# Two of the five mixes of the attention maps go to GpSimd in the last pass of a one-core transformer layer

## The chip, the cores and the metric

The kernel runs on one NeuronCore of a Trainium2 chip. The metric is the device time of one launch in microseconds (us); less is better. The core has TensorE (PE, with its weight loads as PEld), VectorE (DVE), ScalarE (ACT), GpSimd (POOL) and the queue of SyncE (SP), which issues the DMAs. Engines run on their own and meet at semaphores.

## The reference, cut to what matters

One layer of a diffusion backbone: 2048 sample tokens and 128 prompt tokens, width 1024. Six heads of differential attention, each with two score maps over 256 cached and 2048 new keys (2304 in all), then an output projection, a router, and 16 experts of a SwiGLU mixer. The part around the change is this:

```python
def diff_attn_block(q, k, v, lam):
    s = einsum('bqhnd,bkhnd->bnhqk', q, k) * (1.0 / sqrt(HEAD_DIM))
    a = softmax(s, axis=-1)
    a = a[:, 0] - lam * a[:, 1]
    return einsum('bhqk,bkhv->bqhv', a, v)
```

The kernel keeps the two maps unnormalised, as exponentials e0 and e1 (each 128 queries x 2304 keys, f32). It forms e0 + coef * e1, where coef is -lam * sum(e0) / sum(e1) for each query, and divides by sum(e0) after the product with v.

## The kernel before, in words

`stage_heads` runs a first pass of projections and then a pass for each head, h = 1 to 6 (`H`). A pass has 17 steps (i = 0 to 16), one for each tile of 128 queries. A step computes the exponentials of its own tile (its front: scores, maxima, exp) and finishes the attention of the tile before it (its back: mix, turn, product with v, norm, save). The order on each engine is written out by hand, in one function per engine; semaphores carry the dependences (`Event`).

The last pass (h = 6) has no projection for a next head. Its steps 1 to 16 are the "late" ones (`late(s)`), with an order of their own (`late_body` on PE, ACT and DVE; on POOL the common `body`). In such a step s, with p the step before:

- PE: scores of map 0, first group of 1024 keys; `turn(p, 4)`; the other two groups (1024 and 256 keys); `weighted(p, 3)` and `weighted(p, 4)`; `modulation_half`; scores of map 1, first group, which waits for the exponentials of map 0; `turn(s, 0)` and `turn(s, 1)`; the other two groups; `weighted(s, 0)`, `turn(s, 2)`, `weighted(s, 1)`, `weighted(s, 2)`, `turn_out(p)`, `turn(s, 3)`. A `turn(s, n)` transposes the blocks of piece n of the mixed map (piece 0 has two blocks of 128 keys, pieces 1 to 4 have four) and waits for the mix of that piece. `weighted(s, n)` multiplies the transposed piece by v.
- DVE: three maxima of map 0 (L1648) and `negate`; `evacuate(p)`, `coefficient(s)`; `mix(s, 0)`, `mix(s, 1)` (L1641); `mean_square(p)`; `mix(s, 2)`; three maxima of map 1 and `negate`; `normal_out(p)` (L1725), `mix(s, 3)`, `mix(s, 4)`, `first_sums`, `split_out(p)`.
- ACT: exponentials (L1232), copies of the transposed pieces (L1216), the square sum of the output tile.
- POOL: the reciprocal root of the output norm (`orr`, L1570), and in eight of the steps (i = 4 to 11) the low part of one k block of the output projection's weights, in four pieces of 128x256 (L1576).

A mix is one DVE instruction, in place:

```python
nc.vector.scalar_tensor_tensor(a, b, coef[:], a, ALU.mult, ALU.add)
```

Maxima read the scores in PSUM; mixes read both maps in SBUF and write the first. Steps 1 to 15 work on sample tiles with a sample front; step 16 has the prompt's small front and the back of the last sample tile. `last_body` (PE, ACT and DVE) ends the stage and begins the output projection.

The functions that the diff touches:

Of the kernel before, what the change touches and what calls it, by code (L numbers as in the profile page):

```python
# [20 lines left out]
F32 = mybir.dt.float32  # L21
# [3 lines left out]
ALU = mybir.AluOpType  # L25
# [3 lines left out]
P = 128  # L29
D = 1024  # L30
# [7 lines left out]
H = 6  # L38
# [64 lines left out]
def previous(s):  # L103

    if s.j is not None:
        return Slot(s.h, None, s.j, s.odd - 1, s.first)
    if s.i:
        return Slot(s.h, s.i - 1)
    return Slot(s.h - 1, NS) if s.h else None


def late(s):


    return s.h == H and not s.zero
# [43 lines left out]
SPLIT_FROM, LOWS, KS_AHEAD = 4, 4, 6  # L159
# [25 lines left out]
def stage_heads(nc, g, io, outs, held):  # L185
# [8 lines left out]
    with ExitStack() as ctx:  # L194
# [8 lines left out]
        def sem(name):  # L203
            sems.append(held.enter_context(nc.semaphore(name)))
            return sems[-1]
# [3 lines left out]
        def event(name, per, par=None):  # L209
            return Event(sem(name), per, par, (nc.sync, sync_passed))  # L210
# [34 lines left out]
        e = sb("e", [P, 2, 2, KEYS])  # L245
# [121 lines left out]
        def on_back(n_s, n_p):  # L367
            return lambda h, i, front, back, qkv, kq: {"sample": n_s, "prompt": n_p, None: 0}[back]
# [12 lines left out]

        l0_steps, coef_done = event("l0_steps", on_front(3, 3)), event("coef_done", on_back(1, 1))
        l1_steps = event("l1_steps", lambda h, i, front, back, qkv, kq: (2 if h == H and back == "sample" else 1) if back else 0)
        mixed = event("mixed", on_back(5, 1))
        aT_ready, pv_part = event("aT_ready", on_back(5, 1)), event("pv_part", on_back(5, 1))
        aT_act = event("aT_act", lambda h, i, front, back, qkv, kq: {"sample": 5 if h == H else 4, "prompt": 1, None: 0}[back])
        aT_dve = event("aT_dve", lambda h, i, front, back, qkv, kq: 1 if back == "sample" and h < H else 0)
# [11 lines left out]

        c_in, b_in, g1_in, c_packed, c_silu = (sem(n) for n in ("c_in", "b_in", "g1_in", "c_packed", "c_silu"))  # L400
        slab_in = [sem(f"slab_in{q}") for q in range(4)]
        ada_done, mod_done, a_row, picked = (sem(n) for n in ("ada_done", "mod_done", "a_row", "picked"))
        rows_ready, rows_copied, pads_zero = sem("rows_ready"), sem("rows_copied"), sem("pads_zero")
        rows_p_ready, rows_p_copied = sem("rows_p_ready"), sem("rows_p_copied")
        side_in, side_hi, side_lo = sem("side_in"), sem("side_hi"), sem("side_lo")
# [40 lines left out]
        def piece_of(s):  # L446

            return s.i - PIECES_FROM

        def split_of(s):  # L450

            return s.i - SPLIT_FROM if s.h == H and SPLIT_FROM <= s.i < SPLIT_FROM + KD else None
# [347 lines left out]
        def _(pe):  # L800
# [52 lines left out]
            def turn(s, n):  # L853

                blocks = TGROUPS[n] if s.back == "sample" else [0]
                src = e[:, s.prev_par, 0] if s.back == "sample" else ep[:, 0]
                mixed.wait(pe, s, n + 1)
                if s.j is None and s.i == 2 and n == 0 and s.h < H:
                    pe.wait_ge(past_copied, s.h + 1)
                if n == 0 and s.h == 1 and s.j is None and s.i in (1, 2, 4):  # L860
                    pe.wait_ge(catp_hi, NS + s.i // 2)
                    pe.wait_ge(catp_lo, NS + s.i // 2)
                if n == 0:
                    kq_copied.wait(pe, s)
                    o_lo.wait(pe, previous(s) if late(previous(s)) else s)
                    aT_act.wait(pe, s)
                    aT_dve.wait(pe, s)
                elif n >= 2:
                    aT_act.wait(pe, s, n - 1)
                for m, b in enumerate(blocks):  # L870
                    mm = nc.tensor.transpose(ps_t[:, n % 2, m * P:m * P + P], src[:, b * P:b * P + P], g.ident[:])  # L871
                mm.then_inc(aT_ready.sem, 1)
# [316 lines left out]
                modulation(i)  # L1189
            pe.wait_ge(picked, 3)  # L1190
            for half in range(2):
                pe.wait_ge(a_row, half + 1)
                spread_rows(0, half)
            modulation(2)
            pe.wait_ge(mod_done, 3)
# [310 lines left out]
        def _(pool):  # L1506
# [41 lines left out]
            def first_pass(s):  # L1548
# [5 lines left out]
                if s.i + 3 < NT:  # L1554
                    rsqrt_rows(s.i + 3)

            def body(s):
                if s.h == H - 1 and s.j is None and s.i == 2:
                    qkv_ready.wait(pool, s)
                    nc.gpsimd.memset(w_lent[:, 4096:6144], 0.0).then_inc(blk_zero, 1)  # L1560
                if s.h == H - 1 and s.j is None and s.i == NS - 1:
                    pool.wait_ge(past_ready, H)
                    nc.gpsimd.memset(scT_wide, 0.0).then_inc(blk_zero, 1)
                if s.kq:
                    rsqrt_kq(s)
                    rotate(s)
                if s.back:
                    oms_done.wait(pool, s, 1)
                    on_done.wait(pool, s)
                    nc.gpsimd.tensor_tensor(orr[:], oms[:], g.nhalf[:, 0:1], ALU.pow).then_inc(orr_done.sem, 1)  # L1570
                if split_of(s) is not None:
                    k = split_of(s)
                    pool.wait_ge(side_hi, 1 + k + 1)
                    for n in range(LOWS):
                        sl = slice(D // LOWS * n, D // LOWS * (n + 1))
                        nc.gpsimd.tensor_tensor(g.wo[1][k][:, sl], wo_raw[k][:, sl],  # L1576
                                                g.wo[0][k][:, sl].bitcast(F32), ALU.subtract).then_inc(side_lo, 1)
                if s.kq:
                    low_kq(s)

# [21 lines left out]
        def _(dve):  # L1602
# [11 lines left out]
            def coefficient(s):  # L1614

                l0_steps.wait(dve, s)
                over = rl[:, s.prev_par, 1:2]
                if s.back == "sample":
                    sums = [l3[:, s.prev_par, 1, n:n + 1] for n in range(3)]
                    if s.h == H:  # L1620
                        exp_done.wait(dve, s, -1)
                        nc.vector.tensor_scalar(l1[:], sums[0], sums[1], None, ALU.add).then_inc(l1_steps.sem, 1)
                        l1_steps.wait(dve, s, 1)
                        sums = [l1[:], sums[2]]
                    exp_done.wait(dve, s)
                    nc.vector.tensor_scalar(ratio[:], sums[0], sums[1], over, ALU.add, ALU.mult).then_inc(l1_steps.sem, 1)
                else:
                    exp_done.wait(dve, s)
                    nc.vector.tensor_scalar(ratio[:], l3p[:, 1, 0:1], over, None, ALU.mult).then_inc(l1_steps.sem, 1)
                l1_steps.wait(dve, s, 2 if s.h == H and s.back == "sample" else 1)  # L1630
                mixed.wait(dve, s)
                nc.vector.reciprocal(coef[:], ratio[:]).then_inc(coef_done.sem, 1)
                coef_done.wait(dve, s, 1)

            def mix(s, n):
                if s.back == "sample":
                    lo, hi = TGROUPS[n][0] * P, (TGROUPS[n][-1] + 1) * P
                    a, b = e[:, s.prev_par, 0, lo:hi], e[:, s.prev_par, 1, lo:hi]
                else:
                    a, b = ep[:, 0, :], ep[:, 1, :]  # L1640
                nc.vector.scalar_tensor_tensor(a, b, coef[:], a, ALU.mult, ALU.add).then_inc(mixed.sem, 1)  # L1641

            def maximum(s, c, n):
# [272 lines left out]
            def late_body(s):  # L1916

                p = previous(s)
                if not late(p):
                    coefficient(s)  # L1920
                    mix(s, 0)
                    mix(s, 1)
                for n in range(len(groups_of(s))):
                    maximum(s, 0, n)
                    if n == 1:
                        fold(s, 0)
                negate(s, 0)
                if late(p):
                    if s.front == "sample":
                        evacuate(p)  # L1930
                    coefficient(s)
                    mix(s, 0)
                    mix(s, 1)
                    mean_square(p)
                mix(s, 2)
                for n in range(len(groups_of(s))):
                    maximum(s, 1, n)
                    if n == 1:
                        fold(s, 1)
                negate(s, 1)  # L1940
                if late(p) and s.front == "sample":
                    normal_out(p)
                mix(s, 3)
                mix(s, 4)
                first_sums(s)
                if late(p) and s.front == "sample":
                    split_out(p)
                elif late(p):
                    low_out(p)
                if s.j is None and s.i == NS:  # L1950
                    add_bias(s)
# [88 lines left out]
            for i in range(2):  # L2040
                mod_rows(i)
                half = slice(512 * i, 512 * i + 512)
                dve.wait_ge(g1_in, 16)
                dve.wait_ge(mod_done, i + 1)
                nc.vector.tensor_tensor(g1row[:, half], mod[:, D + 512 * i:D + 512 * i + 512], g1row[:, half],
                                        ALU.mult).then_inc(a_row, 1)
            means(0)
            scale_first()
            mod_rows(2)
# [1517 lines left out]
```

## Time and profile before

| what | value |
|---|---|
| time, median of 3 runs | 3191.5 us (3190.7 to 3194.81) |
| the profiled execution: its own time | 3190.09 us |
| its span in the trace | 3188.3 us |
| PE busy over the span | 3087.2 us, 97% |
| DVE busy over the span | 2240.1 us, 70% |
| ACT busy | 1610.0 us, 50% |
| POOL busy | 699.5 us, 22% |
| stretch 1505.10 to 1657.50 us (steps of the last pass): busy PE, DVE, ACT, POOL | 147.99, 144.65, 111.85, 35.06 us of 152.40 |
| length of one such step | 12.17 us |
| granted clock of TensorE there | 1.00 |

The last pass lies at about 1494 to 1692 us of the span; the experts follow from about 1957 us to the end. Steps can be counted by any instruction that comes once in each, such as `orr` on POOL: its starts at 1568.28, 1580.45, 1592.63, 1604.78 are 12.17 us apart. "PE busy" runs from a matmul's start to its modelled end, so that neighbouring matmuls overlap.

### The profile page before, as it was taken

Reading aid. Unit: us, or ns where it says so; the run is one execution under the profiler, and the core shown is the slowest. Engines: PE = TensorE matmul, PEld = TensorE weight load, DVE = VectorE, ACT = ScalarE, POOL = GpSimd, SP = SyncE. Lnnn points to the kernel's source line nnn. Section 1 sums busy time; section 2 is a strip of 40 time slices with the busy share of each in tenths; the row PEclk is TensorE's granted clock in tenths of the full one; section 3 lists DMA queues with packets and bytes.
Section 4 is the critical chain, followed back from the end, with each engine's and each line's share of the span. In section 5 each row is a group of like instructions: output and inputs, shape, how many; then the busy total and the mean of one; then the engine's idle time right before and its main releaser. Section 6 shows DMA issues by size and latency. Waiting matters only on the chain. (4 is left out here: it accounts for less than half of the span.)

```text
span 3188.3 us, 67290 instructions
## 1 busy us (share of the span) xinstructions
PE 3087.2 (97%) x22490; PEld 2802.0 (88%) x22490; DVE 2240.1 (70%) x3957; ACT 1610.0 (50%) x3561; POOL 699.5 (22%) x902
## 2 busy tenths in 40 slices
PE   7989999999999999998999997999999999999999
PEld 5989989998998998997887876999999999989998
DVE  5888878888887887887994557555555555555554
ACT  4656666666666665665772225343334333333332
POOL 2532233333333333332220002111111111111111
PEclk9999999999999999999999997999999999999999
DMA  8754444335335335343435556565555555555664
GB/s 294 259 198 123 127 131 143 118 120 157 118 116 157 121 117 161 120 131 131 126 122 191 202 180 211 191 201 192 185 185 185 185 185 185 185 185 186 198 201 131
DMA packets 341255, 530.37 MB, mean 166 GB/s; under 512 B 29690, under 2 KB 256250, under 8 KB 325882
## 3 DMA queue, kind: packets, MB, share of 16 engines
q1 hardware_dynamic: 330956, 493.47, 47.1%
q0 software_dynamic: 10160, 35.13, 4.4%
q8 instruction: 77, 1.26, 0.2%
q14 instruction: 62, 0.51, 0.0%
HBM read 439.10 MB, written 88.64 MB: 166 GB/s over the span
## 5 line engine op out<-in xcount | busy, mean ns | idle before, releaser
L3212 PE MATMUL ps_gu<-xT,e_w 128*128 128x272 f32 x6144 | 775.9, 288 | 0.2 <-DVE xT L3410 0.2
L3212 PEld LDWEIGHTS ps_gu<-xT,e_w 128*128 128x128 f32 x6144 | 772.1, 188 | 1.6 <-issue 0.3
L1232 ACT ACTIVATE e<-ps_s,negm 128x1024 f32<-128x1024 f32 (+2 forms) x416 | 474.2, 1145 | 241.6 <-DVE negm L1663 200.7
L1648 DVE TENSOR_REDUCE mx<-ps_s 128x1 f32<-128x1024 f32 (+3 forms) x428 | 526.4, 1233 | 66.6 <-PE ps_s L849 62.6
L849 PE MATMUL ps_s<-kT,qT 128*128 128x512 f32 (+1 forms) x1920 | 478.2, 386 | 14.2 <-ACT e L1232 13.0
L3399 DVE TENSOR_TENSOR e_w<-e_raw,e_w 128x2048 fp32r<-128x2048 f32 x126 | 288.5, 2290 | 207.6 <-ACT e_w L3270 207.6
L849 PEld LDWEIGHTS ps_s<-kT,qT 128*128 128x128 f32 x1920 | 341.8, 190 | 86.8 <-ACT e L1232 29.4
L926 PE MATMUL ps_m<-w,hT 128*128 128x384 f32 x2040 | 391.4, 339 | 3.9 <-DVE o L1715 3.9
L891 PE MATMUL ps_m<-v,aT 128*128 128x128 f32 x2816 | 367.7, 277 | 1.9 <-ACT aT L1216 1.9
L926 PEld LDWEIGHTS ps_m<-w,hT 128*128 128x128 f32 x2040 | 348.7, 188 | 5.4 <-issue 5.4
L891 PEld LDWEIGHTS ps_m<-v,aT 128*128 128x128 f32 x2816 | 337.4, 191 | 6.1 <-ACT aT L1216 3.7
L1641 DVE SCALAR_TENSOR_TENSOR e<-e,coef 128x512 f32<-128x512 f32 (+1 forms) x480 | 310.0, 693 | 3.4
L1216 ACT COPY aT<-ps_t 128x512 f32<-128x512 f32 (+2 forms) x406 | 214.4, 533 | 159.4 <-PE ps_t L871 154.8
L3270 ACT CAST e_w<-e_raw 128x2048 fp32r<-128x2048 f32 x126 | 239.9, 1904 | 100.0 <-PE ps_gu L3180 66.7
L871 PE MATMUL ps_t<-ident,e 128*128 128x128 f32 x1728 | 253.5, 274 | 5.6 <-DVE e L1641 5.6
L1510 POOL TENSOR_TENSOR r<-ms,nhalf 128x4 f32<-128x4 f32 x102 | 121.4, 1190 | 480.4 <-ACT ms L1245 480.4
L871 PEld LDWEIGHTS ps_t<-ident,e 128*128 128x128 f32 x1728 | 202.2, 141 | 26.8 <-DVE e L1641 12.0
L3180 PE MATMUL ps_gu<-e_w,hid 128*128 128x512 f32 x768 | 193.4, 401 | 0.0
L3399 DVE TENSOR_TENSOR e_w<-e_raw_more,e_w 128x2048 fp32r<-128x2048 f32 x64 | 146.6, 2291 | 64.8 <-ACT e_w L3270 64.8
L3180 PE MATMUL ps_d<-e_w,hid 128*128 128x512 f32 x768 | 191.7, 399 | 0.0
L3299 ACT CAST hid<-e_h 128x544 fp32r<-128x544 f32 x64 | 41.4, 647 | 296.8 <-DVE e_h L3458 296.8
L3098 POOL DMA_INDIRECT y_prompt<-e_y,i_cur x15 | 34.3, 2288 | 645.9 <-issue 602.7
(442 smaller groups left out, 4193.2 us busy)
## 6 DMA issues: line engine op xcount, KB each, us to landing
hT<-hT_d SPq DMA_DIRECT2D x85, 1024.0 KB, 5.3
e_raw<-w_gate SPq DMA_DIRECT2D x48, 1024.0 KB, 5.2
e_raw<-w_up SPq DMA_DIRECT2D x48, 1024.0 KB, 7.5
e_raw<-w_down SPq DMA_DIRECT2D x32, 1024.0 KB, 14.6
e_raw_more<-w_down SPq DMA_DIRECT2D x32, 1024.0 KB, 7.9
tab<-tabs_d SPq DMA_DIRECT2D x85, 256.0 KB, 2.7
hT_d<-hT SPq DMA_DIRECT2D x17, 1024.0 KB, 3.9
w_lent<-w_ada SPq DMA_DIRECT2D x16, 1024.0 KB, 5.5
```

The lines of the kernel that those rows point to most:

```text
L849: mm = nc.tensor.matmul(ps_s[:, at + x - lo:at + y - lo], lhs, keys, start=(half == 0), stop=(half == 1))
L871: mm = nc.tensor.transpose(ps_t[:, n % 2, m * P:m * P + P], src[:, b * P:b * P + P], g.ident[:])
L891: mm = nc.tensor.matmul(ps_m[:, 0:P], turned[:, m * P:m * P + P], vals, start=(b == 0), stop=(b == last))
L926: mm = nc.tensor.matmul(projected(s), hT[:, s.par, a, k, :], w[:, s.h % 2, b, k, :], start=(k == 0 and a + b == 0), stop=(k == KD - 1 and ...
L1216: nc.scalar.copy(aT[:, n % 2, 0:w_], ps_t[:, n % 2, 0:w_]).then_inc(aT_act.sem, 1)
L1232: nc.scalar.activation(out, src, ACT.Exp, bias=negm[:, s.par, c:c + 1], scale=HD ** -0.5, accum_out=acc).then_inc(exp_done.sem, 1)
L1641: nc.vector.scalar_tensor_tensor(a, b, coef[:], a, ALU.mult, ALU.add).then_inc(mixed.sem, 1)
L1648: nc.vector.tensor_reduce(mx[:, c, n:n + 1], ps_s[:, at:at + hi - lo], AX, ALU.max).then_inc(mx_part.sem, 1)
L3180: mm = nc.tensor.matmul(y_at(half, m), hid[:, b, 4 * part + k, at:at + P], w_view(s, a)[:, k, :], start=(part == 0 and k == 0 and a + b == 0),
L3212: mm = nc.tensor.matmul(ps_gu[:, 2 * (s % 2) + f, 0:SLOTS], w_view(s, a)[:, k, f * P:f * P + P], xT[:, b, k, :], start=(k == 0 and a + b = ...
L3270: nc.scalar.copy(w[:, s % RING, 0, :], raw_at(s)).then_inc(w_hi, 1)
L3399: nc.vector.tensor_tensor(w[:, s % RING, 1, :], raw_at(s), w[:, s % RING, 0, :].bitcast(F32), ALU.subtract).then_inc(w_lo, 1)
```

## The change

In the late steps, mixes 2 and 4 (the third and fifth) go from DVE to GpSimd, where each is two instructions: a product, in place in e1, by coef broadcast along the row, and a sum into e0. PE's `turn(s, 2)` and `turn(s, 4)` wait for a new event, `mixed_pool`; DVE waits for it before it writes coef again. GpSimd's late steps get an order of their own (`late_body`): `mix(s, 2)`, `orr` for step p, `mix(s, 4)`, then the low weight parts of step p, which so come one step later (steps 5 to 12). Elsewhere `orr` stays where it was, and so that no semaphore more is used, `a_row` is merged into `picked` at the kernel's start.

```diff
-        mixed = event("mixed", on_back(5, 1))
+        def on_late(n_late, n_s, n_p):
+            return lambda h, i, front, back, qkv, kq: {"sample": n_late if h == H else n_s, "prompt": n_p, None: 0}[back]
+
+        mixed, mixed_pool = event("mixed", on_late(3, 5, 1)), event("mixed_pool", on_late(4, 0, 0))
...
+        def on_pool(s, n):
+
+            return late(s) and n in (2, 4)
...
-                mixed.wait(pe, s, n + 1)
+                if on_pool(s, n):
+                    mixed_pool.wait(pe, s, n)
+                else:
+                    mixed.wait(pe, s, min(n, 2) + 1 if late(s) else n + 1)
...
+            def mix(s, n):
+                if n == 2:
+                    exp_done.wait(pool, s)
+                    coef_done.wait(pool, s, 1)
+                a, b = mix_operands(s, n)
+                width = a.shape[-1]
+                nc.gpsimd.tensor_tensor(b, b, coef[:].broadcast_to([P, width]), ALU.mult).then_inc(mixed_pool.sem, 1)
+                mixed_pool.wait(pool, s, n - 1)
+                nc.gpsimd.tensor_tensor(a, a, b, ALU.add).then_inc(mixed_pool.sem, 1)
...
+            def late_body(s):
+
+                p = previous(s)
+                mix(s, 2)
+                if late(p):
+                    rsqrt_out(p)
+                mix(s, 4)
+                if split_of(p) is not None:
+                    low_out_weight(split_of(p))
...
                 mixed.wait(dve, s)
+                if late(s):
+                    mixed_pool.wait(dve, s)
                 nc.vector.reciprocal(coef[:], ratio[:]).then_inc(coef_done.sem, 1)
...
                     mean_square(p)
-                mix(s, 2)
...
                 mix(s, 3)
-                mix(s, 4)
                 first_sums(s)
```

## Rows read from the trace of the kernel before

**Rows 1.** Waits over 1500 to 1680 us: engine, line, releaser, total us, times, longest
```profile
PE ps_s L849 <- ACT e L1232: 4.8, 14, 0.3
```
**Rows 2.** Timeline of DVE, one step: start us, us, engine, line, operation, count
```profile
1591.14 0.17 DVE L1632 RECIPROCAL coef<-ratio 128x1 f32<-128x1 f32 x1
1591.34 0.48 DVE L1641 SCALAR_TENSOR_TENSOR e<-e,coef 128x256 f32<-128x256 f32 x1
...
1591.74 0.74 DVE L1641 SCALAR_TENSOR_TENSOR e<-e,coef 128x512 f32<-128x512 f32 x1
...
1592.46 0.74 DVE L1641 SCALAR_TENSOR_TENSOR e<-e,coef 128x512 f32<-128x512 f32 x1
1593.13 2.56 DVE L1648 TENSOR_REDUCE mx<-ps_s 128x1 f32<-128x1024 f32 x2
...
1596.43 0.28 DVE L1725 TENSOR_SCALAR on<-o,orr 128x128 f32<-128x128 f32 x1
1596.62 0.74 DVE L1641 SCALAR_TENSOR_TENSOR e<-e,coef 128x512 f32<-128x512 f32 x1
```
**Rows 3.** Timeline of PE, the same step
```profile
1591.65 1.19 PE L849 MATMUL ps_s<-kT,qT 128*128 128x512 f32 x4 [0.33 <-ACT e L1232]
1592.68 0.82 PE L871 MATMUL ps_t<-ident,e 128*128 128x128 f32 x6
1593.25 1.40 PE L849 MATMUL ps_s<-kT,qT 128*128 128x512 f32 x6
...
1594.93 0.60 PE L871 MATMUL ps_t<-ident,e 128*128 128x128 f32 x4
...
1597.42 0.66 PE L871 MATMUL ps_t<-ident,e 128*128 128x128 f32 x4
```
**Rows 4.** Timeline of PE and DVE in the pass's first late step, and DVE's pair at 1654 us
```profile
1500.58 1.16 PE L849 MATMUL ps_s<-kT,qT 128*128 128x512 f32 x4
...
1501.78 2.58 DVE L1648 TENSOR_REDUCE mx<-ps_s 128x1 f32<-128x1024 f32 x2 [0.74 <-PE ps_s L849]
...
1654.24 2.35 DVE L1648 TENSOR_REDUCE mx<-ps_s 128x1 f32<-128x1024 f32 x2
```
**Rows 5.** Groups of GpSimd by shape: count, then busy us, mean ns of one
```profile
L2779 POOL TENSOR_TENSOR h_prompt<-h_prompt,mod_rows_p 128x512 f32<-128x512 f32 x2 | 2.5, 1270 | 1.8 <-DVE bound L2691 1.8
```
**Rows 6.** Timeline of POOL in a late step with low weight parts
```profile
1580.45 0.99 POOL L1570 TENSOR_TENSOR orr<-oms,nhalf 128x1 f32<-128x1 f32 x1 [8.40 <-DVE oms L1720]
1581.41 2.80 POOL L1576 TENSOR_TENSOR w_raw_rounded<-w_raw,w 128x256 fp32r<-128x256 f32 x4
```
**Rows 7.** Timeline of DVE and POOL where the two meet in SBUF; last, one GpSimd line's durations
```profile
1580.23 0.14 DVE L1720 TENSOR_SCALAR oms<-oss 128x1 f32<-128x1 f32 x1
1580.29 0.74 DVE L1641 SCALAR_TENSOR_TENSOR e<-e,coef 128x512 f32<-128x512 f32 x1
...
1468.43 0.74 POOL L1541 TENSOR_TENSOR parts<-rot,parts 128x256 fp32r<-128x256 f32 x1
1468.50 0.75 DVE L1725 TENSOR_SCALAR on<-o,orr 128x128 f32<-128x128 f32 x1 [0.59 <-POOL orr L1570]
...
287.11 1.41 DVE L1641 SCALAR_TENSOR_TENSOR e<-e,coef 128x512 f32<-128x512 f32 x2
287.81 1.57 POOL L1510 TENSOR_TENSOR r<-ms,nhalf 128x4 f32<-128x4 f32 x1 [5.26 <-ACT ms L1245]
...
478.89 1.41 DVE L1641 SCALAR_TENSOR_TENSOR e<-e,coef 128x512 f32<-128x512 f32 x2
479.19 1.31 POOL L1510 TENSOR_TENSOR r<-ms,nhalf 128x4 f32<-128x4 f32 x1 [5.21 <-ACT ms L1245]
...
L1570 POOL TENSOR_TENSOR orr<-oms,nhalf x102: 550/557/998, 231.1 to 1688.4; 128x1 f32<-128x1 f32 x102
```
**Rows 8.** Timeline of PE in step 16, the last of the pass
```profile
1676.17 0.66 PE L871 MATMUL ps_t<-ident,e 128*128 128x128 f32 x4 [0.22 <-DVE e L1641]
```

## What the change was expected to do

> **What bounds the kernel now.** I read the page first: PE is busy for 97% of the span and DVE for 70%, but that is a mean over stages. The change touches only the last pass over the heads, so I took the waits, the groups of instructions and the timelines of that stretch. There PE is busy for 147.99 us of 152.40 and DVE for 144.65 (the table), so both look full, and the question is which of them waits for the other. The waits name one real hole on PE: the scores of map 1 wait for the exponentials of map 0, 4.8 us in 14 times [rows 1], 0.33 us in each step of 12.17 us [rows 3]. That hole is behind a latency (maxima, then exp), and no mix stands in it.
>
> Does DVE's load delay anything else? A maximum can start about 1.20 us after the first matmul of its group: in the first late step, where DVE stood idle, PE starts at 1500.58 and DVE at 1501.78 [rows 4]. In a steady step PE starts the first group of map 1 at 1591.65 and the second at 1593.25 [rows 3], so the two maxima may start at 1592.85 and 1594.45. DVE starts the first at 1593.13, 0.28 us late, because `mix(s, 2)` stands ahead of it [rows 2]. But the pair then takes 2.56 us, where a pair that waits for nothing takes 2.35 [rows 4]: the second maximum waits some 0.2 us for PE, and ends at 1595.69, which is 1594.45 plus one maximum of 1.22. So DVE's lateness is eaten by the next wait for PE. The pair of map 0 takes 2.57 to 2.58 us in the same way. DVE is busy for 95% of the stretch and yet not what sets the step. What sets it is PE's own stream, in a ring with the maxima and the exponentials.
>
> **What the change takes away.** Two DVE mixes of 0.74 us in each late step, at a pitch of 0.66 to 0.67 [rows 2]: 1.33 us of DVE time. `mix(s, 2)` is covered by the 0.28 us of lateness and the following wait for PE. `mix(s, 4)` stands ahead of the next step's first maximum; that maximum also waits for PE, for its pair is of the slow kind. I count the gain as nothing. The most it could be is the two holes in which DVE has a hand at all, some 0.3 us and 0.2 us a step.
>
> **What it adds on GpSimd.** The trace has GpSimd additions and products of 128x512 f32 at 1.27 us [rows 5], the same size as a mix, so a mix is 2 x 1.27 plus a lag. The lag from a DVE result to GpSimd is 0.08 us: `oms` ends at 1580.37 and `orr` starts at 1580.45 [rows 7]; I take it for GpSimd's own wait too. The broadcast of coef has no row; below, it could save one operand's read, above, I know of no reason for more than the 1.27. I take 1.27. A step on GpSimd is then 4 x 1.27 + 0.16 for the mixes, 0.55 for `orr` [rows 7] and in eight steps 2.80 for the low parts [rows 6]: 8.6 us of 12.17. It fits, and the low parts are needed only behind the pass. If GpSimd ran undisturbed, mix 2 would be ready at 1591.39 + 2.62 = 1594.01, for a `turn(s, 2)` at 1594.93 [rows 3].
>
> **What the two engines do to each other.** It does not run undisturbed [rows 7]. (a) `orr`, a single column, takes 0.55 us alone and 0.99 in the late steps. There `mix(s, 2)` has started 0.16 us ahead of it and ends at 1581.03; `orr` ends 0.41 us later. So GpSimd stood still until the DVE mix was done, and 0.14 us of its start-up was hidden. (b) The other way round: `normal_out` on DVE, 0.28 us when alone [rows 2], takes 0.75 us where a GpSimd subtraction started 0.07 us ahead of it. That ends at 1469.17, `normal_out` at 1469.25. So DVE stands still too, with 0.20 us hidden. (c) Who goes first in a run of mixes? In the first case the last mix of a run starts at 287.77 (its pair started at 287.11, pitch 0.66), GpSimd's `r` at 287.81: `r` ends 0.86 us after that mix. A lead of 0.04 us is enough for DVE. In the second case `r` starts at 479.19 during a mix that ends at 479.64, with one more mix right behind. `r` ends at 480.50, which is 479.64 + 0.86, not the end of the last mix (480.30) + 0.86. So a waiting GpSimd gets in between two mixes that follow each other. There its read was of four elements; the new one is of 512 from two operands.
>
> The Trainium skill says the same (SBUF — State Buffer, "Who interferes with whom"): a DVE operation with two SBUF inputs, or in a two-port mode, and a GpSimd operation that reads SBUF exclude each other for the whole instruction, and the first to start wins. By that rule and with no row the outcome would be the one below; the trace agrees, with 0.99 and 0.75 us for 0.55 and 0.28.
>
> **The sum for a steady step**, on the times of rows 2 and 3. coef is ready at 1591.31. `mix(s, 0)` starts at 1591.34, GpSimd's product asks at 1591.39 and is second. It goes on at 1591.82 and ends at 1591.82 + 1.27 - 0.14 = 1592.95. `mix(s, 1)`, which asked at 1591.74, stands still and ends at 1592.95 + 0.74 - 0.20 = 1593.49, 1.01 us later than now. `turn(s, 1)` is due behind the two transposes of `turn(s, 0)` at 1592.68 + 0.19 = 1592.87 and goes at 1593.55: PE loses **0.68 us**. Behind it the second group of scores, its maximum, `negate` and `normal_out` all come 0.68 us later. GpSimd's sum waits for mix 1 and ends at 1593.49 + 1.13 = 1594.62, in time for `turn(s, 2)` at 1595.61. Then `orr` to 1595.25, the product of mix 4 to 1596.5, its sum from 1596.57 to 1597.84. `normal_out` asks at 1596.43 + 0.68 = 1597.11, in the middle of that sum, and ends at 1597.92; `mix(s, 3)` follows from 1597.84 to 1598.58, and `turn(s, 3)` goes at 1598.64 in place of 1597.42 + 0.68 = 1598.10: **0.54 us** more. DVE then has 1.1 us of small work and is in time for the next maxima. `turn(s, 4)` comes a step later, with over 1 us to spare.
>
> In the eight steps with low parts the first of them asks at about 1597.81, `mix(s, 3)` at 1597.84. If GpSimd goes first, mix 3 ends 0.47 us later. It is too near to call; I take half, 0.24.
>
> Steps 2 to 15 are 14: 14 x (0.68 + 0.54) = 17.1. Low parts: 8 x 0.24 = 1.9 (0 to 3.8). Step 1 costs nothing: its mixes run far ahead of their turns. In step 16 PE already waits for DVE's mix 1 [rows 8], so the whole 1.01 counts, and 0.54 behind it: 1.6. Sum 20.6 us. The profiled execution took 3190.09 us, with a span of 3188.3, and would give 3210.7; the median of the runs is 1.4 higher, so I forecast **3212 us**. If only the first collision happened it would be 14 x 0.68 + 1.0 = 10.5 us (3202); with all low parts ahead, 22.5 (3214). The later weight parts and the merged semaphore cost nothing: GpSimd ends its last low part in step 12, four steps before PE reads it.
>
> **The rivals.**
> - DVE keeps its turn through both mixes (12%). For it: mix 1 starts 0.08 us before mix 0 ends [rows 2], leaving perhaps no gap; against: case (c). The product then ends at 1592.48 + 1.13 = 1593.61, the sum at 1594.96, `turn(s, 2)` is 0.1 late, and `normal_out` and mix 3 lose about 0.1: 14 x 0.2 + 1.5 for step 16 = 4 us, 3196.
> - GpSimd's product gets in ahead of mix 0 (11%). Against: DVE's lag behind coef is 0.03, GpSimd's 0.08. Then product, mix 0, sum, mix 1 alternate: mix 1 ends at about 1594.55, `turn(s, 1)` is 1.73 late, and the low parts meet `normal_out` and mix 3 in eight steps, about 1 us each: 14 x 1.73 + 8 + 1.7 = 34 us, 3225.
> - The collisions don't matter (13%): the wide mixes and additions share SBUF well, unlike the narrow ones. Only step 16 loses, as mix 2 then comes 0.5 us late: 3192.
> - Faster (6%): DVE is what sets the step after all, because its lateness of 0.28 us at the maxima and the 0.33 us hole on PE shrink together. This decides if the second maximum of map 1 starts earlier than now against PE's scores. At most 14 x 0.6 = 8 us: 3183.
> - The forecast itself: 58%.
>
> **How the numbers follow.** Leaving out the undisturbed and the faster case (19%), the range goes from just below the first rival to just above the second: 3195 to 3226. A change of 0.2%, 6.4 us, is about what a measurement of this kernel can tell. Slower by more: the forecast (58%, its own range is 3202 to 3215), GpSimd first, and a small part of the first rival: 0.71. Within it: 0.23. Faster: 0.06.
>
> **What would show it.** In the profile after: a DVE mix of 128x512 in the late steps that takes well over its 0.74 us, about 1.7 for mix 1; `normal_out` at 0.8 there; the GpSimd product at 1.55 us in place of 1.27; PE idle about 0.7 us before `turn(s, 1)` and 0.5 before `turn(s, 3)` with DVE named; the step at 13.4 to 13.9 us in place of 12.17. I am wrong if the step stays within 0.3 us of 12.17, or if DVE's mixes keep their 0.74 us while GpSimd's operations take the whole delay.

## The result and the profile after

The changed kernel takes 3206.89 us, the median of 6 runs (3203.9 to 3209.48), against 3191.1 us for the kernel before in the same session (6 runs, 3190.08 to 3194.81). The ratio is 1.0047, with a 95% interval of 1.0037 to 1.0058: slower by 15.8 us. The profiled execution took 3207.18 us, with a span of 3205.5 us.

The first line of the page gives busy time, share and instruction count of each engine:

```profile
PE 3092.6 (96%) x22490; PEld 2804.7 (87%) x22490; DVE 2239.1 (70%) x3925; ACT 1611.0 (50%) x3561; POOL 778.2 (24%) x966
```

DVE has 32 mixes of 512 columns less than before and yet is busy for 2239.1 us, where it was 2240.1. The groups of the last pass by shape (1490 to 1700 us; count, then busy us, mean ns of one, idle time before) show why:

```profile
L1582 POOL TENSOR_TENSOR e<-e 128x512 f32<-128x512 f32 x32 | 46.0, 1438 | 2.5
L1684 DVE SCALAR_TENSOR_TENSOR e<-e,coef 128x512 f32<-128x512 f32 x32 | 40.8, 1275 | 0.0
...
L1580 POOL TENSOR_TENSOR e<-e,coef 128x512 f32<-128x512 f32 x32 | 37.0, 1156 | 92.2 <-DVE coef L1679 87.7 <-ACT e L1249 4.5
...
L1768 DVE TENSOR_SCALAR on<-o,orr 128x128 f32<-128x128 f32 x14 | 6.2, 443 | 0.0
```

A mix of 512 columns that stays on DVE now takes 1275 ns in the mean, against 740 [rows 2]. Where one of them stands still behind GpSimd (shown by the experiments below), the time counts as busy. A reader who looks only at shares sees an engine as full as before, and no wait beside it. The timeline of DVE in one step shows which mixes are long (start, duration, line, operation, idle time before it in brackets):

```profile
1600.32 0.17 DVE L1679 RECIPROCAL coef<-ratio 128x1 f32<-128x1 f32 x1
1600.52 1.93 DVE L1684 SCALAR_TENSOR_TENSOR e<-e,coef 128x256 f32<-128x256 f32 x2
...
1602.44 1.21 DVE L1691 TENSOR_REDUCE mx<-ps_s 128x1 f32<-128x1024 f32 x1
...
1606.10 0.44 DVE L1768 TENSOR_SCALAR on<-o,orr 128x128 f32<-128x128 f32 x1
1606.46 1.23 DVE L1684 SCALAR_TENSOR_TENSOR e<-e,coef 128x512 f32<-128x512 f32 x1
```

GpSimd in the same step:

```profile
1600.63 1.28 POOL L1580 TENSOR_TENSOR e<-e,coef 128x512 f32<-128x512 f32 x1 [4.18 <-DVE coef L1679]
1601.98 1.61 POOL L1582 TENSOR_TENSOR e<-e 128x512 f32<-128x512 f32 x1
1603.54 0.56 POOL L1587 TENSOR_TENSOR orr<-oms,nhalf 128x1 f32<-128x1 f32 x1
1604.06 1.05 POOL L1580 TENSOR_TENSOR e<-e,coef 128x512 f32<-128x512 f32 x1
1605.18 1.27 POOL L1582 TENSOR_TENSOR e<-e 128x512 f32<-128x512 f32 x1
1606.41 3.25 POOL L1593 TENSOR_TENSOR w_raw_rounded<-w_raw,w 128x256 fp32r<-128x256 f32 x4
```

And PE:

```profile
1601.87 0.38 PE L888 MATMUL ps_t<-ident,e 128*128 128x128 f32 x2
1602.51 0.66 PE L888 MATMUL ps_t<-ident,e 128*128 128x128 f32 x4 [0.26 <-DVE e L1684]
...
1607.74 0.66 PE L888 MATMUL ps_t<-ident,e 128*128 128x128 f32 x4 [0.59 <-DVE e L1684]
```

The first two mixes take 1.93 us where they took 1.15 (0.48 + 0.74, overlapping by some 0.08) [rows 2]. The product of mix 2 asked 0.11 us behind mix 0, waited for its end and went ahead of mix 1. `turn(s, 1)` starts 0.64 us behind the start of `turn(s, 0)`. Before, the two formed one row of six, a transpose every 0.11 us [rows 3], so it started 0.22 us behind: 0.42 us are lost there. (PE's idle time in brackets counts from the modelled end of the matmul before, so it shows only 0.26.) At the other end of the step the first low weight part asks at 1606.41, 0.05 us ahead of mix 3 (1606.46), and mix 3 takes 1.23 us. The waits over 1490 to 1700 us (total us, times, longest) have a name now that before had only a small share:

```profile
PEld ps_t L888 <- DVE e L1684: 18.0, 30, 1.2
PE ps_t L888 <- DVE e L1684: 10.3, 24, 1.0
...
PE ps_s L863 <- ACT e L1249: 4.7, 14, 0.3
```

The hole on PE at the scores of map 1 is unchanged: 4.7 us in 14 times, 4.8 before [rows 1]. In a step without low parts, mix 3 keeps its time:

```profile
1527.69 0.43 DVE L1768 TENSOR_SCALAR on<-o,orr 128x128 f32<-128x128 f32 x1
1528.05 0.74 DVE L1684 SCALAR_TENSOR_TENSOR e<-e,coef 128x512 f32<-128x512 f32 x1
```

**Where the time is.** From one `coef` to the next, a step took 12.17 us before. Now the steps without low parts take 12.74 (+0.57; the sixth of them, from step 15 to step 16 with its small front, went from 10.58 to 11.06) and the eight with low parts 13.23 (+1.06): 6 x 0.57 + 8 x 1.06 = 11.9 us; from the `coef` of step 2 to that of step 16 the two traces read 168.80 and 180.89, a difference of 12.1. The last interval, from the `coef` of the last sample tile to the one behind it, grew from 9.24 to 11.61: 2.4. The interval of step 1 grew from 18.55 to 19.26: 0.7. Sum 15.2 us, against 15.8 between the medians. The spans differ by 17.2; 2.5 us of that stood between the two traces before the first late mix, and the change doesn't touch that part. Single traces differ by some microseconds outside the pass: from its end to the end of the kernel the twelve traces of this case take 1500.9 to 1504.9 us. So differences of 2 us between kernels rest on the step lengths more than on the totals.

The last interval has a second cost in it. Before, PE waited for DVE twice there, for 0.63 us and for 0.22 [rows 8]:

```profile
1675.50 0.44 PE L871 MATMUL ps_t<-ident,e 128*128 128x128 f32 x2 [0.63 <-DVE e L1641]
...
1677.55 2.00 PE L891 MATMUL ps_m<-v,aT 128*128 128x128 f32 x16
```

PE's timeline in the changed kernel, then two stretches with their granted clock in the last column but two (busy us of each engine before it):

```profile
1692.24 0.66 PE L888 MATMUL ps_t<-ident,e 128*128 128x128 f32 x4 [1.01 <-DVE e L1684]
...
1694.32 2.89 PE L908 MATMUL ps_m<-v,aT 128*128 128x128 f32 x16
1697.04 0.27 PE L984 MATMUL ps_s<-ident,on 128*128 128x128 f32 x1
```

```profile
1693.00:1695.00 2.00, 2.00 (x12) 2.00 (x11) 1.31 (x4) 1.22 (x3) 2.00 (x3) 0.50 0.00 0
1695.00:1697.00 2.00, 2.00 (x14) 2.00 (x14) 0.00 (x0) 0.54 (x3) 1.54 (x2) 0.68 0.03 8
```

The first wait is as before (0.62 us), the second has grown from 0.22 to 1.01. Behind them PE was granted 0.50, the 1.2 GHz level, for the two microseconds of the first row and a part of the second (0.68 in the mean), and the 16 products with v took 2.89 us; they took 2.00 before.

### The profile page after: what moved, and what is told of

Its sections match the earlier page's. It is cut to its first block and busy times, and to the rows that moved or that the text cites. A ratio compares the mean times of both kernels' runs of the same rounds, so it can differ in the third digit from the quotient of the medians.

```text
span 3205.5 us, 67338 instructions
## 1 busy us (share of the span) xinstructions
PE 3092.6 (96%) x22490; PEld 2804.7 (87%) x22490; DVE 2239.1 (70%) x3925; ACT 1611.0 (50%) x3561; POOL 778.2 (24%) x966
## 5 line engine op out<-in xcount | busy, mean ns | idle before, releaser
L888 PE MATMUL ps_t<-ident,e 128*128 128x128 f32 x1728 | 256.4, 274 | 15.8 <-DVE e L1684 15.1
```

## The experiments

Ten kernels ran, in three groups that each shared runs of the kernel before: it stood at 3191.08 us beside experiments 1 to 4, at 3190.6 beside 5 to 7 and at 3191.73 beside 8 to 10. Edits are against the changed kernel unless said otherwise. "Step" is the distance between two `coef` instructions in the steady part.

**1. GpSimd's product behind DVE's mix 1.**

```diff
                     coef_done.wait(pool, s, 1)
+                    mixed.wait(pool, s, 2)
```

> The changed kernel, with one more wait: GpSimd's product for mix 2 waits until DVE has ended mix 1. Theory (the two engines exclude each other in SBUF): mix 1 on DVE is back at 0.74 us, turn(s, 1) no longer waits, GpSimd's sum ends about 3.6 us after coef, just when turn(s, 2) is due (3.62), and the product of mix 4 comes so late that normal_out meets it only briefly. Step 12.2 to 12.3 us in place of 12.74 and 13.23; time about 3194, up to 3205 if GpSimd's sum gets in ahead of mix 3. Rival (GpSimd is simply slow and PE waits for its results): its results come later still, so the time is above the changed kernel's 3206.9, about 3212.

Measured: 3196.15 us, ratio 1.0017 (1.0008 to 1.0026). Steps of 12.18 us, but two at 13.47 and 13.20. One wait takes most of the loss away, though GpSimd's mix 2 starts later. Of the 5.1 us left, the two long steps have 2.3 and the last interval 2.07 (11.31 where it was 9.24). The two long steps are decided by a hair. DVE's mix 3 and GpSimd's sum of mix 4, in a step of 12.18 and in the one of 13.47:

```profile
1597.29 0.75 DVE L1685 SCALAR_TENSOR_TENSOR e<-e,coef 128x512 f32<-128x512 f32 x1
1609.50 1.82 DVE L1685 SCALAR_TENSOR_TENSOR e<-e,coef 128x512 f32<-128x512 f32 x1
```

```profile
1597.33 1.86 POOL L1583 TENSOR_TENSOR e<-e 128x512 f32<-128x512 f32 x1
1609.51 1.27 POOL L1583 TENSOR_TENSOR e<-e 128x512 f32<-128x512 f32 x1
```

With a lead of 0.04 us DVE goes first and GpSimd stands still, at no cost to PE. With 0.01 GpSimd goes first, mix 3 takes 1.82 us, and PE's `turn(s, 3)` waits:

```profile
1611.38 0.66 PE L888 MATMUL ps_t<-ident,e 128*128 128x128 f32 x4 [0.81 <-DVE e L1685]
```

The step of 13.20 has the same meeting, and 1.0 us is what it costs. The other 0.3 us of the step of 13.47 are something else: nearly every kernel here has one step that is 0.2 to 0.3 us longer than its neighbours (12.46 in the kernel before, 12.45 in experiment 2, 13.52 in the changed kernel), and it is left out of the step lengths below.

**2. Also the sum of mix 4 behind DVE's mix 3.**

```diff
                     coef_done.wait(pool, s, 1)
+                    mixed.wait(pool, s, 2)
...
                 mixed_pool.wait(pool, s, n - 1)
+                if n == 4:
+                    mixed.wait(pool, s, 3)
                 nc.gpsimd.tensor_tensor(a, a, b, ALU.add).then_inc(mixed_pool.sem, 1)
```

> As the run before, and GpSimd's sum of mix 4 (with the low weight parts behind it) also waits until DVE has ended mix 3. No GpSimd operation then meets a DVE operation with two SBUF inputs. Theory: every DVE mix at 0.74 us, step 12.17 to 12.25 us in all steps, time 3190 to 3194: the loss is gone, and nothing is gained, since DVE did not set the step before either. Rival one (slow GpSimd): above 3206.9. Rival two (DVE's relief of 1.33 us a step is worth something once the collisions are gone): step under 12.0, time under 3188.

Measured: 3193.12 us, ratio 1.0008 (0.9999 to 1.0017). Steps are 12.17 to 12.19 us but for one, and in them all DVE mixes of 512 columns take 0.74 or 0.75. What is left is the last interval, 11.31 us where it was 9.24: 2.07 us, as much as the whole difference of 2.0 between the medians. There PE waits for GpSimd itself, at the granted clock of 1.00:

```profile
1679.58 0.66 PE L888 MATMUL ps_t<-ident,e 128*128 128x128 f32 x4 [1.77 <-POOL e L1585]
```

**3. A bystander: all five mixes on DVE, and GpSimd does the same four operations on a scratch tile that nobody reads.**

```diff
-            return late(s) and n in (2, 4)
+            return False
...
-                a, b = mix_operands(s, n)
-                width = a.shape[-1]
+                a = b = parts[:].rearrange("p a b c -> p (a b c)")
+                width = 4 * P
```

(with `mix(s, 2)` and `mix(s, 4)` back in DVE's order and `mixed` at five again)

> All five mixes on DVE as before, and GpSimd does the same four operations in a late step, but on a scratch tile that nobody reads; no engine waits for their results (only the next coef does, long after). Theory (exclusion): DVE's mixes 1 and 2 stand still behind GpSimd's product and sum, the maxima of map 1 come 1.7 us late; with the low parts mixes 3 and 4 as well. Step about 13.9 us without and 15 us with low parts, time about 3226 (3215 to 3235), slower than the changed kernel. Rival (the loss is PE's wait for GpSimd's results): no change, 3191.

Measured: 3217.32 us, ratio 1.0083 (1.0068 to 1.0099). Nobody reads the scratch tile, and `orr`, the one result of GpSimd that DVE needs within a step, is there 2.6 us before `normal_out` starts. Yet the steps take 13.45 us, and 14.2 with low parts. DVE, then GpSimd:

```profile
1589.95 1.93 DVE L1685 SCALAR_TENSOR_TENSOR e<-e,coef 128x256 f32<-128x256 f32 x2
1591.87 1.46 DVE L1685 SCALAR_TENSOR_TENSOR e<-e,coef 128x512 f32<-128x512 f32 x1
...
1596.55 2.36 DVE L1685 SCALAR_TENSOR_TENSOR e<-e,coef 128x512 f32<-128x512 f32 x2
```

```profile
1590.05 1.29 POOL L1581 TENSOR_TENSOR parts<-parts,coef 128x512 f32<-128x512 f32 x1 [4.74 <-issue]
1591.41 1.37 POOL L1583 TENSOR_TENSOR parts<-parts 128x512 f32<-128x512 f32 x1
...
1594.82 1.04 POOL L1583 TENSOR_TENSOR parts<-parts 128x512 f32<-128x512 f32 x1
1595.82 3.69 POOL L1594 TENSOR_TENSOR w_raw_rounded<-w_raw,w 128x256 fp32r<-128x256 f32 x4
```

The pair of mixes takes 1.93 us, as in the changed kernel, and each further mix that GpSimd meets is long too. So what holds DVE is that both engines work in SBUF at once, not waiting for a result. The size was expected too large, 3226 in a range of 3215 to 3235; here the sum on one tile takes 1.04 us alone, not 1.27.

**4. The relief by itself: the kernel before with mixes 2 and 4 of the late steps left out on every engine** (their part of the mixed map stays e0, so it computes less).

```diff
-                mix(s, 2)
...
-                mix(s, 4)
```

> The kernel before, with mixes 2 and 4 of the late steps left out on every engine (that part of the attention maps stays unmixed). It shows what DVE's relief is worth at most. Theory (PE's stream with the maxima and exponentials sets the step): step 12.1 to 12.17 us, 3189.5 to 3192. Rival (DVE sets the step): 15 steps less up to 0.6 us, about 3183.

Measured: 3191.3 us, ratio 1.0000 (0.9991 to 1.0009), steps 12.17. DVE's maxima now wait for PE (the last row is a pair):

```profile
1593.15 1.23 DVE L1648 TENSOR_REDUCE mx<-ps_s 128x1 f32<-128x1024 f32 x1 [0.34 <-PE ps_s L849]
1594.73 1.23 DVE L1648 TENSOR_REDUCE mx<-ps_s 128x1 f32<-128x1024 f32 x1 [0.36 <-PE ps_s L849]
...
1599.37 2.59 DVE L1648 TENSOR_REDUCE mx<-ps_s 128x1 f32<-128x1024 f32 x2 [0.56 <-PE ps_s L849]
```

The 1.33 us of DVE time a step that the change sets free buy nothing, even if nobody has to do them.

**5. The low weight parts behind DVE's mix 3.**

```diff
                 if split_of(p) is not None:
+                    mixed.wait(pool, s, 3)
                     low_out_weight(split_of(p))
```

> The changed kernel, with one more wait: the low weight parts start only when DVE has ended mix 3. Theory: in the changed kernel the first low part gets in ahead of mix 3 in eight steps and costs 0.49 us each. Here all late steps take 12.74 us, mix 3 takes 0.74 us in all, time 3.9 us less than the changed kernel: about 3203. Rival (those steps are longer because GpSimd has more to do): the wait makes it worse, 13.3 us and more.

Measured: 3202.02 us, ratio 1.0035 (1.0022 to 1.0048). All steps but one take 12.72 to 12.76 us. The extra 0.49 us of the eight steps was the low parts ahead of mix 3: 8 x 0.49 = 3.9 us, and the ratio falls by 0.0012, 3.8 us. The two ratios' intervals overlap, so it is the steps of the trace that show it. This trace also has step 16 with the same waits, 0.63 and 1.01 us:

```profile
1690.58 0.66 PE L888 MATMUL ps_t<-ident,e 128*128 128x128 f32 x4 [1.01 <-DVE e L1685]
...
1693.57 1.16 PE L908 MATMUL ps_m<-v,aT 128*128 128x128 f32 x8 [0.31 <-ACT aT L1233]
1694.57 0.27 PE L984 MATMUL ps_s<-ident,on 128*128 128x128 f32 x1
```

```profile
1691.00:1693.00 2.00, 1.97 (x19) 1.78 (x16) 1.65 (x4) 0.94 (x3) 2.00 (x3) 1.00 0.00 0
```

Here the granted clock stays at 1.00. `turn(s, 1)` to `turn_out` takes 3.99 us where the changed kernel has 4.80, and the last interval 10.80 where it has 11.61. So of the 2.4 us of step 16, 1.56 are waits and 0.81 the clock in that one execution.

The waits have three parts. `turn(s, 1)` starts 2.18 us behind `coef` where it was 1.40: 0.78 us, DVE's mix 1. `turn(s, 2)` starts 1.13 us behind it where it was 0.94: 0.19 us, for GpSimd's sum of mix 2. And from there to `turn_out` it is 2.86 us for 2.28: 0.58 us. There PE waits for ACT's copy of piece 2, and ACT does the output norm of step 16 ahead of that copy and waits for `orr`, which on GpSimd now stands behind mix 2:

```profile
1692.65 0.40 ACT L1285 ACTIVATE on<-o,orr 128x128 f32<-128x128 f32 x1 [0.78 <-POOL orr L1587]
```

**6. The product reads two full operands: e1 x e0 in place of e1 x coef** (the two pieces then hold other values).

```diff
-                nc.gpsimd.tensor_tensor(b, b, coef[:].broadcast_to([P, width]), ALU.mult).then_inc(mixed_pool.sem, 1)
+                nc.gpsimd.tensor_tensor(b, b, a, ALU.mult).then_inc(mixed_pool.sem, 1)
```

> The changed kernel, with GpSimd's product taken of the two maps (e1 times e0) in place of e1 times coef, so that it reads two operands of 512 columns; that output differs. Theory: the product then takes the 1.27 us that the prediction had taken for it, in place of 1.03, DVE's mix 1 stands still 0.24 us longer and everything behind on GpSimd comes 0.24 to 0.48 us later. normal_out then meets the sum of mix 4 for longer and mix 3 behind it. Step 13.3 us or so without and 13.7 with low parts, time 3212 to 3218. Rival (the broadcast costs or saves nothing): 3206.9.

Measured: 3215.32 us, ratio 1.0075 (1.0058 to 1.0092); steps 13.23 and 13.70. The product takes 1.27 us alone, and the difference reaches DVE in full (the pair of mixes takes 2.19 us for 1.93):

```profile
1590.72 2.19 DVE L1684 SCALAR_TENSOR_TENSOR e<-e,coef 128x256 f32<-128x256 f32 x2
...
1596.55 0.68 DVE L1768 TENSOR_SCALAR on<-o,orr 128x128 f32<-128x128 f32 x1
1597.15 1.23 DVE L1684 SCALAR_TENSOR_TENSOR e<-e,coef 128x512 f32<-128x512 f32 x1
```

```profile
1590.83 1.53 POOL L1580 TENSOR_TENSOR e<-e 128x512 f32<-128x512 f32 x1 [4.21 <-DVE coef L1679]
...
1594.53 1.27 POOL L1580 TENSOR_TENSOR e<-e 128x512 f32<-128x512 f32 x1
```

**7. The mixes of step 16 all on DVE.**

```diff
-            return late(s) and n in (2, 4)
+            return late(s) and s.i < NS and n in (2, 4)
```

(with the orders of DVE and GpSimd and the counts of both events to match)

> The changed kernel, with all five mixes of step 16 (the last of the pass) on DVE. In the changed kernel that step costs 0.78 us for mix 1 and about 1.6 us while TensorE's granted clock is at its lower level behind the longer idle time. Theory: both go, 2.4 us less than the changed kernel, about 3204.5, and the granted clock stays at 1.00 through 12 us behind the last coef. Rival (the clock falls there anyhow): only 0.8 us less.

Measured: 3203.21 us, ratio 1.0041 (1.0027 to 1.0055). The last interval is 9.25 us, as before, and the 16 products with v take 2.00 us again. By the intervals that is 2.36 us less than the changed kernel, by the ratios 1.9. The split that was expected, 0.78 us and about 1.6, was wrong: the waits are 1.56 and the clock 0.81 (experiment 5).

**8 and 9. One mix alone on GpSimd: only mix 4, then only mix 2.**

```diff
-            return late(s) and n in (2, 4)
+            return late(s) and n == 4
```

> The changed kernel with mix 2 back on DVE; only mix 4 stays on GpSimd, behind orr, and the low weight parts behind it. My theory (what counts is when GpSimd asks): orr starts 1.5 us behind coef and is held by mix 2 of DVE, the product follows 2.5 us behind coef at 1.03 us and the sum at 1.28, both under DVE's maxima in PSUM, and end 4.8 us behind coef, ahead of normal_out at 5.3: steps without low parts stay at 12.17 us. With low parts these run from 4.8 to 7.6 us behind coef and meet normal_out and mix 3: up to 0.7 us in each of 8 steps. Together some 3195 to 3198 us. Rival, that each GpSimd mix costs alike wherever it stands: half of the loss of the changed kernel, 8 us, spread over all 14 steps (12.5 us each), 3199 us.

```diff
-            return late(s) and n in (2, 4)
+            return late(s) and n == 2
```

> The changed kernel with mix 4 back on DVE behind mix 3; only mix 2 stays on GpSimd. My theory: its product still gets in between mix 0 and mix 1, so DVE's pair takes 1.93 us for 1.15, PE's turn(s, 1) waits 0.45 us more in every step (12.62 us), the sum runs under the maxima. The low weight parts now stand from 3.8 to 6.6 us behind coef and meet mix 3 at 5.9 us in 8 steps for up to 0.5 us. Step 1 0.7 us and step 16 some 2 us. Together 3200 to 3204 us. Rival, that each GpSimd mix costs alike wherever it stands: 3199 us, with both this kernel and the one that keeps only mix 4 at 12.5 us a step.

Measured: mix 4 alone 3193.74 us, ratio 1.0008 (0.9999 to 1.0017); mix 2 alone 3203.41 us, ratio 1.0038 (1.0024 to 1.0051). The steps:

| kernel | step without low parts | with low parts |
|---|---|---|
| before | 12.17 | 12.17 |
| mix 4 alone | 12.17 | 12.62 |
| mix 2 alone | 12.65 | 13.13 |
| both (the change) | 12.74 | 13.23 |

Two instructions of the same kind and size cost 0.48 us a step in one place and nothing in the other. With mix 4 alone GpSimd works while DVE reads PSUM for its maxima:

```profile
1522.12 0.98 POOL L1587 TENSOR_TENSOR orr<-oms,nhalf 128x1 f32<-128x1 f32 x1 [8.80 <-DVE oms L1762]
1523.08 1.03 POOL L1580 TENSOR_TENSOR e<-e,coef 128x512 f32<-128x512 f32 x1
1524.19 1.27 POOL L1582 TENSOR_TENSOR e<-e 128x512 f32<-128x512 f32 x1
```

The sum ends at 1525.46, and `normal_out` comes at 1525.92 with its 0.28 us. The rival of a price that does not depend on the place is out. The low parts cost 0.45 to 0.49 us in each of the three kernels that have them near `normal_out` and mix 3. For mix 4 alone 3195 to 3198 us was expected, and the median lies below it. By its steps the loss is 8 x 0.45 = 3.6 us, by the medians 2.0; the interval of the ratio, up to 5.4 us, holds both.

**10. Both waits of experiment 2, and step 16 on DVE.**

```diff
                     coef_done.wait(pool, s, 1)
+                    mixed.wait(pool, s, 2)
...
+                if n == 4:
+                    mixed.wait(pool, s, 3)
                 nc.gpsimd.tensor_tensor(a, a, b, ALU.add).then_inc(mixed_pool.sem, 1)
...
-            return late(s) and n in (2, 4)
+            return late(s) and s.i < NS and n in (2, 4)
```

> The changed kernel with both waits of the spaced version (GpSimd's product of mix 2 behind DVE's mix 1, its sum of mix 4 behind DVE's mix 3) and with the mixes of step 16 all on DVE. My theory: the loss is the sum of the meetings in steps 1 to 15 and of step 16, and nothing else, so it is gone: every step 12.17 us, the gap from coef to the next coef in step 16 at 9.25 us as before, the time within 0.1% of the kernel before (3189 to 3193 us). Rival, that the two instructions for one, the wider semaphore or the later weight parts cost something by themselves: 2 us or more remain. Rival, that the relief of DVE is worth something once the meetings are gone: under 3188 us.

Measured: 3190.37 us, ratio 0.9996 (0.9987 to 1.0005); steps 12.18, the last interval 9.25. The loss is gone and nothing is won: thirty mixes run on GpSimd for free. With experiment 4, in which nobody does these mixes and the time is the same, it follows, to the 0.1% of the intervals, that no other place for them beats the kernel before: DVE's load doesn't set the step.

## Why the prediction was right

The forecast was 3212 us, its own range 3202 to 3215; measured 3206.89. The mechanism is the one named; the sum was too large by its second and first terms, and its term for step 16 is right by luck.

- **The relief counts nothing.** Right: experiment 4, ratio 1.0000. The faster rival, with up to 8 us, is out.
- **The product goes between mix 0 and mix 1.** Right, in every step. Predicted was a mix 1 that ends 1.01 us later and a PE that loses 0.68. Measured 1.93 us for 1.15 on the pair, and steps longer by 0.48 where only this happens (only mix 2 on GpSimd). The mis-sized term is the product: "the broadcast of coef has no row ... I take 1.27", and it takes 1.03. With 1.27 (experiment 6) the pair takes 2.19, 1.04 us more, as worked out. Over 14 steps this term is 6.7 us where 9.5 was in the sum.
- **`normal_out` and mix 3 meet the sum of mix 4: 0.54.** The order came out otherwise. The sum ended just as mix 3 asked, and mix 3 kept 0.74 us; only `normal_out` was held, 0.43 us for 0.28. The second mix adds 0.09 us a step (12.65 to 12.74), not 0.54. It is the same error: two products 0.24 us shorter bring GpSimd through earlier, and the meeting is mostly missed. With the longer product the steps take 13.23, 1.06 more than before, against a predicted 1.22. This term is 1.3 us, not 7.6, the largest miss of the sum.
- **The low parts against mix 3: 0.24 as half of 0.47.** The loss of 0.47 was right (0.49), the half was not: GpSimd was ahead in all eight steps, by 0.05 us. 3.9 us, not 1.9; the upper bound of 3.8 stood in the text.
- **Step 16: 1.6.** The waits cost 1.56, but the agreement is luck. The text had 1.01 us for mix 1 and 0.54 for `normal_out` and mix 3 behind it. Mix 1 costs 0.78; mix 3 costs nothing there. The other 0.77 come from GpSimd's own results, which PE (0.19) and, through ACT's wait for `orr`, PE again (0.58) now wait for (experiment 5). The sum had no such wait, though one of the rivals named it (mix 2 coming 0.5 us late in step 16). In the profiled execution the lower clock behind these waits added 0.81, another term that the sum did not have.
- **Step 1: 0.** Measured 0.7 in one trace, but open: that interval is 18.5 to 20.8 us over the kernels here, and 19.39 in experiment 10, whose steady steps have no long mix. It can't be put down to the change.

So the sum of 20.6 was really 6.7 + 1.3 + 3.9 + 1.6, with 0.8 for the clock and 0.7 open: 15.0. Two terms were too large, one was too small and one, the clock, was missing, and a part of the errors cancelled.

The rival in which DVE keeps its turn is out (the pair would be 1.15 us), as is the one in which GpSimd's product gets in ahead of mix 0 (mix 0 starts 0.20 us behind the start of `coef`, as in rows 2, and GpSimd is held). That the wide instructions share SBUF is out by the bystander. Among the signs that were named, a mix 1 "well over its 0.74, about 1.7" came as about 1.5; `normal_out` "at 0.8" as 0.44; the product "at 1.55" as 1.28; PE idle "about 0.7 us before `turn(s, 1)`" as 0.26 (the turn itself 0.42 late), and "0.5 before `turn(s, 3)`" as 0.59 in the steps with low parts alone; the step "at 13.4 to 13.9" as 12.74 and 13.23.

## What to carry to other kernels

Before work is moved from DVE to GpSimd, write down for each moment of the step which of the two reads SBUF: the price is set by where the GpSimd instruction asks, 0.48 us under a run of DVE mixes and nothing under maxima in PSUM. A wait that holds GpSimd back until DVE's run is over can be worth more than an early start; here two such waits took back most of 15.8 us. And an engine that is busy for 95% of a stretch is not the bound if its next instruction waits for another engine anyway: leave the work out altogether once, and see whether the time moves.

## What the runs showed of the hardware

- GpSimd's duration depends on how many different operands it reads. A product of 128x512 with a broadcast column took 1.03 us; a sum of a tile with itself 1.04; a product or sum of two different tiles 1.27. The Trainium skill (GPSIMD Engine Reference, "2.1 Instruction dispatch") says that the two read streams of such an instruction take turns on one physical read port, so that a second input costs time. The runs agree for two tiles, 1.27 against 1.03; that a broadcast or a repeated operand escapes it stands on these runs alone.
- Which engine goes first is decided by some hundredths of a microsecond: with a lead of 0.04 us DVE kept its turn, with 0.01 it lost it (experiment 1). In the twelve steady steps of that trace in which DVE kept it, its lead was 0.02 to 0.08 us; where it lost it, the step grew by 1.0 us (13.20 for 12.18). A schedule that keeps clear of a meeting by so little changes from step to step.
- Engines that both wait take turns: in the changed kernel the low parts take 3.25 us for 2.80 [rows 6] with `mix(s, 3)` between two of them, and with two mixes there, in the bystander, 3.69.
- DVE's maxima, which read PSUM, kept 1.21 to 1.23 us under GpSimd's sums. The Trainium skill (SBUF — State Buffer, "Who interferes with whom") has it that a DVE instruction with at most one SBUF input, outside its two-port modes, does not contend; the maxima agree. `normal_out`, a product of 128x128 with one tile as input, is held: 0.28 us alone, 0.44 under a GpSimd sum.
- Behind the same waits of PE in step 16, 0.62 or 0.63 and then 1.01 us, one execution was granted 0.50 (the changed kernel) and two stayed at 1.00 (the low parts behind mix 3; mix 2 alone). With the longer product the second wait was 1.24 us and the granted clock stayed at 1.00 as well. The runs don't tell why.
